# Another order for the beginning of attention: scores between the last projection's columns, weight splits later

## What was changed

- TensorE: inside the last block, `score(1)` comes after the first column tail, `turn_probs(0)` and `score(2)` after the third. The loop behind the block leaves these out.
- VectorE and ScalarE: the four first rounds and splits of the output weights, which stood ahead of the first add and exponential, are spread out behind, one for every two items, together with the four that follow. Adds, exponentials, tanh, SiLU and first copies are interleaved in a new order.
- The rounding and splitting of branch A's output stands at every second item.
- The first two probability buffers move to memory that branch A doesn't use, so two copies no longer wait for it.
- The values of the second group are loaded from item 8 on, not from item 12 on; GpSimd's gate products stand between maskings; the later weight loads follow the new order.

```diff
-LATE_WEIGHTS = 7
+RAMP = 6
+    late_splits = {RAMP + 2 + 2 * k: NIN + RAW + k for k in range(2 * HALF)}
 # sync: loads
-                    sp.wait_ge(branch_used, 2 * GROUPS)
...
+            late_loads = {t + BRING + 1: n for t, n in late_splits.items()}
             for t in range(BRING, ITEMS):
                 g, h = divmod(t, H)
                 load_bias(t)
-                if t >= BRING + 2 and t < BRING + 2 + HALF:
-                    load_w(NIN + HALF + t - BRING - 2)
-                if g == 1 and h >= LC:
-                    load_values(1, h - LC)
-                if g >= 2 and h < LC:
+                if t in late_loads:
+                    load_w(late_loads[t])
+                if g and h < LC:
                     load_values(g, h)
 # gpsimd
             for t in range(BRING):
                 mask_bias(t)
...
-            for t in range(BRING, ITEMS):
+            mix_gate(0)
+            mask_bias(BRING)
+            mask_bias(BRING + 1)
+            for c in range(1, GROUPS):
+                mix_gate(c)
+                mask_bias(BRING + 1 + c)
+            for t in range(BRING + 1 + GROUPS, ITEMS):
                 mask_bias(t)
 # tensor
                 if step == 3:
                     score(0)
+                if step == HALF:
+                    score(1)
+                if step == HALF + 2:
+                    turn_probs(0)
+                    score(2)
...
             for u in range(1, ITEMS // 2):
-                score(u)
-                turn_probs(2 * u - 2)
+                if u > 2:
+                    score(u)
+                if u > 1:
+                    turn_probs(2 * u - 2)
                 if u >= 2:
                     sum_values(u - 2)
                 turn_probs(2 * u - 1)
 # scalar
             def copy_probs(t):
                 act.wait_ge(p_turned, t + 1)
-                if 2 <= t < PRING:
-                    act.wait_ge(outa_made, t)
-                elif t >= PRING:
+                if t >= PRING:
                     act.wait_ge(summed_v, (t - PRING) // 2 + 1)
...
-            for k in range(HALF):
-                round_w(n + k)
             for t in range(2):
                 exp_item(t)
-            for c in range(GROUPS):
+            tanh_gate(0)
+            for t in range(2, 4):
+                exp_item(t)
+            for c in range(1, 3):
                 tanh_gate(c)
-            for t in range(2, ITEMS + 2):
+            copy_probs(0)
+            exp_item(4)
+            tanh_gate(3)
+            copy_probs(1)
+            exp_item(5)
+            for t in range(2, RAMP - 2):
+                copy_probs(t)
+            for t in range(RAMP, ITEMS + 2):
                 copy_probs(t - 2)
                 if t < ITEMS:
                     exp_item(t)
-                if t - 2 < GROUPS:
-                    round_outa(t - 2)
-                if 0 <= t - LATE_WEIGHTS < HALF:
-                    round_w(NIN + HALF + t - LATE_WEIGHTS)
+                c, odd = divmod(t - RAMP, 2)
+                if c < GROUPS and not odd:
+                    round_outa(c)
+                if c < 2 * HALF and odd:
+                    round_w(NIN + c)
 # vector
-            for k in range(HALF):
-                split_w(n + k)
             for t in range(2):
                 add_bias(t)
-            for c in range(GROUPS):
+            silu_gate(0)
+            for t in range(2, 4):
+                add_bias(t)
+            for c in range(1, 3):
                 silu_gate(c)
-            for t in range(2, 2 + GROUPS):
-                add_bias(t)
-                copy_probs(t - 2)
-                split_outa(t - 2)
+            copy_probs(0)
+            add_bias(4)
+            copy_probs(1)
+            add_bias(5)
+            silu_gate(3)
+            for t in range(2, RAMP - 2):
+                copy_probs(t)
...
-            for t in range(2 + GROUPS, ITEMS + 2):
+            for t in range(RAMP, ITEMS + 2):
...
-                if 1 <= t - LATE_WEIGHTS <= HALF:
-                    split_w(NIN + HALF + t - LATE_WEIGHTS - 1)
+                c, odd = divmod(t - RAMP - 1, 2)
+                if 0 <= c < GROUPS and not odd:
+                    split_outa(c)
+                if t - RAMP >= 2 and c < 2 * HALF and odd:
+                    split_w(NIN + c)
```

More of the change, by code:

```diff
@@ L166, in build_program @@
         [("k_T", [P, 2, H // 2, SLOTS * GW + CTX], F32R)])
-    (w_b,), (q, *more_scores), out_bufs = overlay(
+    (w_b,), (q, *more), out_bufs = overlay(
         "at_queries", [("w_b", [P, KT, 2, DA], F32R)],
-        [("q", [P, 2, H // 2, NG, P], F32R)] + [(f"scores{i}", [P, KEYS], F32) for i in range(2, SRING)],
+        [("q", [P, 2, H // 2, NG, P], F32R)] + [(f"scores{i}", [P, KEYS], F32) for i in range(2, SRING)]
+        + [(f"p_T{i}", [P, len(CHUNKS), P], F32) for i in range(2)],
         [(f"x_res{i}", [P, D], F32) for i in range(OT)] + [(f"result{i}", [P, DA], F32) for i in range(4)])
@@ L177, in build_program @@
         [(f"scores{i}", [P, KEYS], F32) for i in range(2)])
-    qkn, scores = (qkn0, qkn1), (*at_scores, *more_scores)
+    qkn, scores = (qkn0, qkn1), (*at_scores, *more[:2])
     (normed_first, _, x_third, _, normed_second, _, x_fourth), streaming, spreading, gating, attending = overlay(
@@ L191, in build_program @@
         [(f"v_win{i}", [P, DA], F32) for i in range(LC)]
-        + [("p_T0", [P, len(CHUNKS), P], F32), ("p_T1", [P, len(CHUNKS), P], F32)]
         + [(f"v_win{LC + i}", [P, DA], F32) for i in range(LC)]
-        + [("stream_pad", [P, DA], F32), ("rden", [P, DA], F32)])
+        + [("stream_pad", [P, GROUPS * OWN], F32), ("rden", [P, DA], F32)])
     x_cols, hf0, hf1, s_hi0, s_hi1, s_lo0, s_lo1, v_sb0, v_sb1 = streaming
@@ L198, in build_program @@
     v_gate, mixed, branch = gating[0], gating[1], gating[2:]
-    p_T, v_win, rden = attending[LC:LC + 2], (attending[:LC], attending[LC + 2:LC + 2 + LC]), attending[-1]
+    v_win, rden = (attending[:LC], attending[LC:2 * LC]), attending[-1]
     (junk,), (ws_T, bs_bc, sgu_bc), late_p_T = overlay(
@@ L203, in build_program @@
         [(f"p_T{i}", [P, len(CHUNKS), P], F32) for i in (2, 3)])
-    p_T = (*late_p_T, *p_T)
+    p_T = (*late_p_T, *more[2:])
     banks = es.enter_context(nc.psum_tensor("banks", [P, 8, DA], F32))
@@ L484, in _ @@
                     load_mask(g + 1)
-                if 2 * H + LC <= t < 2 * H + LC + RAW:
-                    load_w(NIN + KT + t - 2 * H - LC)
             sp.wait_ge(scored, ITEMS // 2)
@@ L556, in mask_bias, with mix_gate @@
                                         ALU.subtract).then_inc(bias_ready, 1)
-            for t in range(BRING):
-                mask_bias(t)
-            for c in range(GROUPS):
+            def mix_gate(c):
                 pool.wait_ge(ga_silued, c + 1)
@@ L565, in _ @@
                                         ).then_inc(outa_made, 1)
-            for t in range(BRING, ITEMS):
+            for t in range(BRING):
+                mask_bias(t)
+            mix_gate(0)
[5 more added lines that the diff above has]
+            for t in range(BRING + 1 + GROUPS, ITEMS):
                 mask_bias(t)
@@ L1439, in copy_probs @@
                 dve.wait_ge(p_turned, t + 1)
-                if 2 <= t < PRING:
-                    dve.wait_ge(outa_made, t)
-                elif t >= PRING:
+                if t >= PRING:
                     dve.wait_ge(summed_v, (t - PRING) // 2 + 1)
```

## What the kernel has to compute

```python
h = rms_norm(x, norm_g) * (1.0 + scale) + shift
a_u, a_v, a_g, b_q, b_k, b_v, b_g = split(h @ w_in)             # 7 blocks of 512 columns
out_a = gelu(a_u) * (w_s @ rms_norm(gelu(a_v)) + b_s) * silu(a_g)
s_lat = q @ k_window * scale + bias                              # 8 heads, 8x16 window, masked outside
s_ctx = q @ k_ctx * scale
out_b = softmax([s_lat, s_ctx]) @ [v_window, v_ctx] * silu(b_g)
new_x = x + gate * (concat([out_a, out_b]) @ w_out)
```

## Where the time went without the edit

| | before |
|---|---|
| median of 3 runs | 399.13 us |
| profiled execution: time, span of the slowest core | 396.69 us, 394.9 us |
| TensorE matmuls busy | 369.8 us (94%) |
| VectorE, ScalarE, GpSimd busy | 208.9 (53%), 178.2 (45%), 89.4 us (23%) |
| chain that ended last, by engine | TensorE 89%, DMA 3%, ScalarE 3%, VectorE 2% |
| granted TensorE clock, mean of the slowest core | 0.986 |

### One profiled run, no edit

How to read it: one execution, slowest core, us unless ns; L and a number is a source line. 1 busy time by engine, 2 the same in 40 slices (tenths; PEclk the granted TensorE clock), 3 DMA queues, 4 the chain that set the end, 5 groups by cost and what they waited for, 6 DMA issues and landing times.

```text
span 394.9 us, 6051 instructions; the slowest of 8 cores (393.4 to 394.9 us)
## 1 busy us (share of the span) xinstructions
PE 369.8 (94%) x2230; PEld 301.3 (76%) x2230; DVE 208.9 (53%) x465; ACT 178.2 (45%) x368; POOL 89.4 (23%) x84
## 2 busy tenths in 40 slices
PE   0869999999999999999999999996998999999995
PEld 0646777888888888888888888885786888788884
DVE  2342333784666613788325864255587667511654
ACT  3653535761554421625437523164586676601400
POOL 3200000432222101062350800007345455000000
PEclk9989999999999999999999999999799999999999
DMA  7998856248878645764449064141456874510322
GB/s 211 319 289 279 235 140 182 72 171 187 171 151 179 104 134 156 240 192 152 167 137 294 27 169 137 28 125 49 150 174 178 249 211 125 171 44 2 107 108 106
DMA packets 40642, 62.41 MB, mean 158 GB/s; under 512 B 17604, under 2 KB 22212, under 8 KB 39588
## 3 DMA queue, kind: packets, MB, share of 16 engines
q1 hardware_dynamic: 40612, 62.02, 54.8%
HBM read 57.29 MB, written 7.01 MB: 163 GB/s over the span
## 4 chain that ended last, share of the span: by engine, by line
PE 89%; DMA 3%; ACT 3%; DVE 2%; issue 1%; SPq 0%; POOL 0%; DVEq 0%; ACTq 0%
PE banks L313 23%; PE banks L314 22%; PE banks L315 22%; PE banks L789 6%; PE banks L811 5%; PE banks L776 4%; DMA x_third<-x_rows 2%; PE banks L628 2%; PE banks L601 2%; ACT scores L1096 1%; PE banks L578 1%; PE banks L752 1%; DMA v_win<-v_rows 1%; PE banks L638 1%; DVE scores L1433 1%
## 5 line engine op out<-in xcount | busy, mean ns | idle before, releaser
L313 PE MATMUL banks<-w_a,act_hi 128*128 128x512 f32 x160 | 64.3, 402 | 1.7 <-DVE w_b L1153 1.7
L314 PE MATMUL banks<-w_a,act_hi 128*128 128x512 f32 x160 | 63.0, 394 | 0.0
L315 PE MATMUL banks<-w_a,act_lo 128*128 128x512 f32 x160 | 62.9, 393 | 0.0
L896 ACT ACTIVATE w_a<-w_raw 128x512 fp32r<-128x512 f32 x64 | 38.4, 628 | 46.8 <-DMA w_raw<-weights 38.6
L1153 DVE TENSOR_TENSOR w_a<-w_raw,w_a 128x512 fp32r<-128x512 f32 x56 | 37.4, 691 | 25.4 <-ACT w_a L896 25.4
L555 POOL TENSOR_TENSOR bias<-mask,bias 128x440 f32<-128x440 f32 x32 | 37.0, 1162 | 32.4 <-DMA bias<-bias_tables 32.4
L313 PE MATMUL banks<-act_hi,w_a 128*128 128x512 f32 x96 | 38.0, 395 | 0.0
L315 PE MATMUL banks<-act_hi,w_a 128*128 128x512 f32 x96 | 37.5, 390 | 0.0
L314 PE MATMUL banks<-act_lo,w_a 128*128 128x512 f32 x96 | 37.4, 390 | 0.0
L313 PEld LDWEIGHTS banks<-w_a,act_hi 128*128 128x128 f32 x160 | 30.4, 190 | 8.2 <-DVE w_b L1153 1.8
L522 POOL TENSOR_TENSOR h_rstd<-h_meansq,minus_half 128x8 f32<-128x8 f32 x14 | 23.9, 1709 | 52.1 <-DVE h_meansq L1203 52.1
(11 more groups left out here) (134 smaller groups left out, 667.7 us busy)
## 6 DMA issues: line engine op xcount, KB each, us to landing
w_raw<-weights SPq DMA_DIRECT2D x72, 256.0 KB, 4.2
w_mod<-w_mod SPq DMA_DIRECT2D x8, 1024.0 KB, 8.0
bias<-bias_tables SPq DMA_DIRECT2D x32, 220.0 KB, 3.3
x_t<-x_rows SPq DMA_DIRECT2D x8, 512.0 KB, 5.8
w_gate<-w_gate SPq DMA_DIRECT2D x8, 512.0 KB, 6.0
x_cols<-x_columns SPq DMA_DIRECT2D x6, 512.0 KB, 8.5
v_win<-v_rows SPq DMA_DIRECT2D x12, 240.0 KB, 4.1
v_rows<-v_sb SPq DMA_DIRECT2D x32, 80.0 KB
```

What stands on the lines that cost most here:

```text
L313: nc.tensor.matmul(bank, left[0], right[0], start=first, stop=False)
L314: nc.tensor.matmul(bank, left[0], right[1], start=False, stop=False)
L315: return nc.tensor.matmul(bank, left[1], right[0], start=False, stop=last)
L896: nc.scalar.activation(w_slot(n)[:, 0, :], raw[n % RAW][:], ACT.Copy).then_inc(w_hi, 1)
```

## Timing with the edit

Run time went down by 0.7%.

The changed kernel takes 395.7 us, median of six runs (394.8 to 396.35); the kernel before takes 398.44 us. The ratio is 0.993, 95% interval 0.9909 to 0.9951: faster by 2.7 us. The forecast was 392.9 us. Medians are over all executions, ratios leave out those in which the cores of a die ran long at a lower granted clock, and to leave them out of the medians too would move each from here on by at most 0.4 us. The kernel before was measured again beside each later series and took 398.97 us and 398.6 us there, so ratios compare runs of different series better than times do.

A forecast was written before the change was run, and what follows sets the result against it. Where the change acts, TensorE should set the time but doesn't. Gains of 5.7 + 1.5 less 1.0 given back, about 6.2 us, led to 392.9 us, 8 times in 10 between 390.0 and 396.5.

The forecast's parts named there:

- The lost time at the beginning: Pairs 1 to 7 lose 8.6 to 8.9 us; scores and first transpose between gate-block column tails gain 5.7 us by pair 4.
- What is given back: Moved splits, 0.69 us each, beside gate splits and group work make VectorE's pairs cost 4.6 to 5 us until pair 7: about 1 us lost.
- The value loads: Second group's values, asked for four items earlier, should end the wait near 300 us: worth 1 to 2 us, summed as 1.5.
- The strongest way to the other side: Adds, copies and SiLUs block each other, TensorE stalls between gate-block tails, its clock falls: 402 us; no separate chance given.

## Review

### Why the prediction was half right

The change gained 2.7 us (395.7 against 398.44, ratio 0.993, interval 0.9909 to 0.9951); 6.2 us were forecast. The measured time lies within the stated range of 390.0 to 396.5 us, near its upper end, and the direction was right, but the size was more than twice too large: the range was wide enough to hold a term that was mis-sized.

**Main cause of the measured outcome.** The new beginning (scores between the column tails, adds before weight splits, values earlier) made attention reach pair 7, counted from 0 to 15, sooner by 6.3 us, and the splits of the output weights, five of which now stood in VectorE's queue behind pair 7's scores and ahead of adds that later scores need, took 3.3 us back between pairs 7 and 15. Those eight pairs took 34.65 us before and 37.99 us after. With the eight splits cut to 8 of 512 columns, and nothing else touched, the kernel took 391.28 us and these pairs 35.23 us. So the eight splits cost 4.4 us in the changed kernel.

**The lost time at the beginning: right.** I read 8.6 to 8.9 us lost up to pair 7 and forecast 5.7 us gained at pair 4 by putting scores and the first transpose between the gate block's column tails. Measured from pair 0's scores it was 6.1 us. The granted clock of 0.67 from 275 to 285 us, which followed a standstill of TensorE, is 1.00.

**What is given back: the step that failed.** I said that VectorE's pairs would cost 4.6 to 5 us "until pair 7" and that about 1 us would be given back by the moved splits. It was 4.4 us. The other two terms, 5.7 for the beginning and 1.5 for the values, add up to 7.2 us, and with the splits cut short the gain was 7.2 us (398.44 to 391.28; 7.7 us against the kernel before as measured in that series; the cut ones include the four that had stood in attention before too). Two things were missed.
- The new schedule puts one split at every second item up to item 22, that is up to pair 11. Before, the last split within attention was over at 297.5 us, ahead of pair 7. The bill had to be carried four pairs further, where pairs also carry the scaling and gating of their group; pairs there took up to 5.2 us.
- I priced a split at 0.69 us. Begun while GpSimd ran a masking it took 0.98 to 1.38 us, and five of the eight did. With the maskings from item 8 on cut to 8 of 440 columns all splits took 0.68 us, pairs 7 to 15 took 35.96 us, and the kernel 393.15 us. The overlap cost 2.5 us, which includes two stretched splits of branch A's output; so about half of the 4.4 us is this. In the kernel before, the four splits in attention had all started outside a masking, at 0.68 us each, and that hung on the timing: with only the value loads moved in that kernel, two of the four took 1.28 and 1.45 us.

**The value loads: right in kind, too small, and not independent.** I gave the earlier values of the second group 1 to 2 us. With the late load put back into the changed kernel the time was 398.4 us, so they are worth 2.7 us there (2.2 us by the ratios), with a 2.45 us wait for the last tile and scores behind it that took 2.11 us instead of 1.22. Without them the change has no gain left that is clear of noise (ratio 0.9986, 0.9964 to 1.0008). But the early load alone in the kernel before gave 399.32 us, ratio 1.0013 (0.9987 to 1.0038): nothing, since there it stands beside weight loads, and GpSimd waited up to 6.54 us for a bias tile. I had added this term to the others as if it were free-standing. With the late load the pairs caught up with the loads and most of the beginning's gain turned into that wait.

**Parts that only pay together.** With the four first splits back ahead of the first add the kernel took 397.34 us (ratio 0.9949, 0.9921 to 0.9977); with the value loads late as well 401.99 us, slower than before by 0.9% (ratio 1.0088). In both, pair 1's scores, now inside the gate block, waited 2.75 and 3.02 us for the first adds. What is left of the change then, TensorE's new order with the new order of adds, copies and gate work, is thus a loss here. With the values in time alone it gains 0.5%, with the adds started at once alone nothing clear of noise, and with both 0.7%. What the moved probability buffers and the spread splits of branch A's output do by themselves was not measured.

**The strongest way to the other side** was a standstill between the column tails with a fall of the clock, at 402 us. The kernel as changed has none there. With the four splits ahead it is there, 2.75 us of waiting and then a granted clock of 0.66 from 265 to 270 us, and that kernel took 397.34 us. So this alone was not worth 402 us; the 401.99 us came with the late values as a second cause.

### What to carry to other kernels

When work is moved out of a pressed stretch, follow it to where it lands, item by item until its last piece: a stretch in which TensorE is busy without a gap may have only a little room left on VectorE (24.55 of 35 us busy before, between 302 and 337 us, and yet waits appeared after). What counts is the chain from one pair's scores over both adds to the next pair's scores, and whatever stands between these two adds. Price an elementwise operation by what runs beside it: in this kernel the next step to try, not tried here, is to keep operations of VectorE with two inputs in SBUF away from GpSimd's. And forecast a change of several parts by its coupled chain (adds, bias tiles, values), not by a sum of separate gains.

### What the runs showed of the hardware

VectorE's splits, with both inputs in SBUF, did not share with GpSimd's maskings; they waited. A split alone takes 0.68 us, one that began in a masking 0.98 to 1.38 us. Cut to 8 columns, the four splits that began in a masking took 0.24 to 0.92 us and the others 0.15 or 0.16 us:

```profile
298.20 1.13 POOL L553 TENSOR_TENSOR bias<-mask,bias 128x440 f32<-128x440 f32 x1 [1.97 <-DMA bias<-bias_tables]
...
298.43 0.92 DVE L1172 TENSOR_TENSOR w_a<-w_raw,w_a 128x8 fp32r<-128x8 f32 x1
...
303.79 0.15 DVE L1172 TENSOR_TENSOR w_a<-w_raw,w_a 128x8 fp32r<-128x8 f32 x1
```

The 0.92 us is about what was left of the masking (298.20 + 1.13 - 298.43 = 0.90 us), and the other three (0.76, 0.49 and 0.24 us, with 0.73, 0.46 and 0.22 us left) fit as well. It goes the other way too: in the kernel before, a masking that began 0.04 us behind a split took 1.63 us instead of 1.12. The Trainium skill, "SBUF — State Buffer", section "SBUF: two separate sides", says that the two engines hold a common pair of ports as "an exclusive lock, not a bandwidth split", for a VectorE operation with two SBUF inputs against a GpSimd operation that reads SBUF. These rows agree with that rule. The adds, which read one input from PSUM, kept their 0.87 to 0.88 us.

The longer standstills here were paid twice: after TensorE's wait of 2.45 us for a value tile, with the value load late, the twelve score matmuls took 2.11 us instead of 1.22; the granted clock was 0.55 from 300 to 305 us, near the lower of its two levels (1.2 of 2.4 GHz), and 1.00 in the five us behind. With that load late and the splits ahead it was 0.66 from 300 to 310 us. After the 1.12 us wait for values in the kernel before it stayed at 1.00.
